# First two token tiles of a hybrid encoder layer: x transposed from float32, pieces in another order, tile 2's x columns projected inside the first mixer, 21 weight pieces cast straight into ring slots

## Chip, cores and metric

One Trainium2 chip, all 8 NeuronCores, one launch. Every core computes one of the 8 prompt streams and one of the 8 running streams with the same program; nothing passes between cores. The metric is device time in microseconds (us) of the slowest core, and a time is the median of several executions.

## What is computed

One layer with two token mixers side by side, then a SwiGLU network (reference, cut):

```python
proj = jnp.einsum('bld,de->ble', x, w_in)           # [z | x, B, C | dt | q | k | v]
xbc = jax.nn.silu(causal_conv4(xbc_with_history))   # width 4, per channel
y = ssd_scan(xs, dt, a, bm, cm, ssm_state)          # 8 heads x 64, 2 groups, state 128
y = gated_rms_norm(y + d_skip * xs, z, ssm_norm_w)
o = band_attention(q, k, v, slopes, sinks)          # own chunk of 64 and the two before
mix = concat(y, o) @ w_out
h = layer_norm(ALPHA * x + mix, ln1_g, ln1_b)
y = layer_norm(ALPHA * h + (silu(h @ w_gate) * (h @ w_up)) @ w_down, ln2_g, ln2_b)
```

Per core the prompt is 4096 rows of 1024, the sample (running stream) 64 rows. `w_in` has 2312 columns, `w_gate` and `w_up` 2816 each. All weights arrive in float32 and are used in bfloat16. Returned are y of both streams and the last convolution rows, SSD states, keys and values.

## The kernel before, in words

**Tiles.** t = 0 is the sample (64 rows, padded to one block of 128), t = 1 to 8 are the prompt's tiles of 512 rows (4 blocks b of 128). Tile 0 is worked together with tile 1.

**Items.** A list `ORDER` of items (stage, t, i) is written out by the program, and every engine walks the same list, doing its own part of each item, in order. Stages in a tile: `xt` (transpose x into `xT`, TensorE, emptied by ScalarE and VectorE in turn), projections `x`, `k`, `v`, `dt`, `kvo`, `q`, `z`; `cv` and `cs` (convolution taps on ScalarE and VectorE, SiLU on ScalarE); the mixer, software pipelined over blocks (`L`, `sc`, `fa`, `seg`, `MT`, `pv`, `ya`, `st`, `gn`, `bb`, `mt`, `oa`, `os`, `ob`), where `oa` is the output projection and `os`, `ob` the first layer norm; `ht` (transposes of h), `gu` (11 steps of gate and up), `dn` (down, 8 x 5 half units in tile 1), `la` and `lb` (second norm). `gu` and the convolution of the next tile alternate, as do `dn` and the next tile's mixer. In tile 1 there is no earlier tile to alternate with: the first projections, the first mixer and tile 2's projections run alone.

**Weights.** `wp` in HBM holds 43 pieces of 128 x 2048 float32 (1 MB): 0 and 1 are z, 2 and 3 q, 4 k and v, 5 to 8 x/B/C, 9 to 30 gate and up in turn, 31 to 42 down. The tiles use them from a ring of 6 SBUF slots (bfloat16, 512 KB each), loaded in the order of `LOADS`, load n into slot n % 6 after the piece of load n - 6 was used (`used`). A bfloat16 copy of every piece is kept in HBM scratch `wscr`; from tile 2 on SyncE loads the slots from it (`load`, L464). The first time every piece must be cast, which only GpSimd's DMA queue does:
- pieces 0 to 8: `load_cast` (L524) casts from `wp` into a slot, SyncE's `store` (L468) then writes the slot to `wscr`;
- pieces 9 to 42: `convert` (L502) casts from `wp` to `wscr`, HBM to HBM, as a transfer of 16 rows of 16384; then the slot is loaded. GpSimd issues ten of these right after the first input loads, then the six loads that are tile 2's first (`load_again`, L532), then twelve more, and one or two per `gu` step of tile 1.

**Inputs.** x is loaded twice: in bfloat16 by a casting transfer on GpSimd's queue into `xb` (the same memory as `hT`), for the transposes, and in float32 on SyncE's queue into `hb`, for the residual. For tile 1 the first are items `xb`, the second follow the nine stores.

**Warm matmuls.** In t < 2 `warm` (L647) puts matmuls without use ahead of four waits: 10 in `dtb`, 3 in `ya`, 4 in `st`, 5 in `mt`. `dense` gives projections the PSUM banks 0 to 3 in turn, `two` a pair of banks of 2 to 7.

**Aliases.** `PT`, `xdte` and `xsD` of the mixer lie in `xT`; `decay` and `MT` in `Upre` (`pre_ld`), the memory into which the x columns are projected. So the next tile's `xt` waits for the end of a mixer's use, and its x projection for the end of `ya`.

## Time and profile before

| what | value |
|---|---|
| median of 3 runs | 1707.55 us (1706.39 to 1708.84) |
| profiled execution, its own time | its span on the slowest core, 1703.7 us; the page gives no other figure for it |
| spans of the 8 cores in it | 1697.9 to 1703.7 us |
| median of all runs less that span | 3.85 us |
| TensorE busy / VectorE / ScalarE / GpSimd | 1574.3 / 975.6 / 600.9 / 491.8 us |
| mean granted TensorE clock, per core | 0.969 to 0.983 |
| HBM read, written | 257.49 MB, 39.87 MB |

The profile is of one core, the slowest. PE is TensorE, DVE VectorE, ACT ScalarE, POOL GpSimd, SP SyncE. Busy time counts compute instructions, not waits or DMA issues. q0 is the DMA queue that GpSimd feeds, q1 the one that SyncE feeds; both run on the same 16 DMA engines. A row's bracket says how long the engine was idle before it and what ended that.

### The profile page before, as it was taken

How to read it: one execution, taken by the hardware profiler on the slowest of the kernel's cores; microseconds unless marked ns; L12 is line 12 of the kernel's file. 1: busy time of each engine (PE TensorE's matmuls, PEld its weight loads, DVE VectorE, ACT ScalarE, POOL GpSimd, SP SyncE). 2: the span in 40 equal slices, each digit the busy share in tenths (PEclk: the TensorE clock that was granted, in tenths of full speed). 3: DMA queues.
4: the chain of work that ended last, by engine and by line, in shares of the span. 5: the costliest groups of instructions: out<-in, count | busy, mean ns of one | idle time of the engine just before them, and what ended most of it. 6: DMA issues, size and time to landing. Idle time of an engine off the chain costs nothing.

```text
span 1703.7 us, 32205 instructions; the slowest of 8 cores (1697.9 to 1703.7 us)
## 1 busy us (share of the span) xinstructions
PE 1574.3 (92%) x11118; PEld 956.5 (56%) x11118; DVE 975.6 (57%) x1503; ACT 600.9 (35%) x974; POOL 491.8 (29%) x517
## 2 busy tenths in 40 slices
PE   3778779999999999999999999999999999997996
PEld 2444535577546764576546754576446764575455
DVE  2638237384575847485566747485656737486114
ACT  2455313342433342343433443343333443343210
POOL 1222023010740147001820146011810155012803
PEclk9889989999999999999999999999999999998998
DMA  9899979922546235623555255613553245512533
GB/s 185 188 157 179 123 173 198 208 69 100 181 157 180 72 137 186 203 83 115 183 169 144 72 172 175 192 69 125 186 195 106 80 163 177 169 69 81 198 118 118
DMA packets 68376, 249.43 MB, mean 146 GB/s; under 512 B 8310, under 2 KB 8566, under 8 KB 67484
## 3 DMA queue, kind: packets, MB, share of 16 engines
q1 hardware_dynamic: 54368, 193.71, 35.4%
q0 software_dynamic: 13552, 53.11, 17.2%
q8 instruction: 96, 1.57, 0.4%
q14 instruction: 60, 0.49, 0.1%
q10 hardware_dynamic: 300, 0.55, 0.1%
HBM read 257.49 MB, written 39.87 MB: 175 GB/s over the span
## 4 chain that ended last, share of the span: by engine, by line
PE 81%; DVE 6%; DMA 5%; issue 4%; ACT 2%; POOL 1%; DVEq 0%; ACTq 0%; SPq 0%; POOLq 0%
PE bank L879 35%; PE bank L911 16%; PE bank L700 8%; PE bank L849 6%; PE bank L687 3%; DMA sb_slot<-wscr 3%; PE bank L858 2%; DMA sb_hT<-x 1%; PE bank L773 1%; PE bank L758 1%; PE bank L762 1%; DVE sb_F L1201 1%; PE bank L793 1%; PE bank L719 1%; PE bank L666 1%
## 5 line engine op out<-in xcount | busy, mean ns | idle before, releaser
L879 PE MATMUL bank<-sb_hT,sb_slot 128*128 128x512 bf16 x2816 | 610.7, 379 | 3.0 <-DVE sb_hT L1346 1.4
L879 PEld LDWEIGHTS bank<-sb_hT,sb_slot 128*128 128x128 bf16 x2816 | 274.6, 98 | 333.1 <-issue 4.1
L911 PE MATMUL bank<-sb_slot,sb_act 128*128 128x256 bf16 x2816 | 332.6, 274 | 5.7 <-DVE sb_act L1366 3.2
L911 PEld LDWEIGHTS bank<-sb_slot,sb_act 128*128 128x128 bf16 x2816 | 273.2, 99 | 52.4 <-issue 13.0
L1366 DVE TENSOR_TENSOR sb_act<-sb_sgf,bank 128x512 bf16<-128x512 f32 x176 | 118.3, 684 | 260.7 <-PE bank L879 248.8
L1201 DVE SCALAR_TENSOR_TENSOR sb_F<-sb_pre,sb_cf,sb_F 128x512 f32<-128x512 bf16 x192 | 243.4, 1269 | 19.5 <-ACT sb_F L1000 6.1
L1101 ACT ACTIVATE sb_sgf<-bank 128x512 f32<-128x512 f32 x176 | 105.1, 597 | 405.7 <-PE bank L879 365.1
L700 PE MATMUL bank<-sb_xT,sb_slot 128*128 128x512 bf16 x768 | 178.5, 390 | 27.5 <-DMA sb_slot<-wscr 16.4
L514 POOL TENSOR_TENSOR sb_hb<-sb_hb,sb_cf 128x1024 f32<-128x1024 f32 x61 | 152.1, 2493 | 25.6 <-ACT sb_hb L1112 24.9
L516 POOL TENSOR_TENSOR sb_hb<-sb_hb,sb_cf 128x1024 f32<-128x1024 f32 x61 | 151.9, 2490 | 9.0 <-POOL sb_hb L514 0.4
L700 PEld LDWEIGHTS bank<-sb_xT,sb_slot 128*128 128x128 bf16 x768 | 76.2, 100 | 118.9 <-issue 38.0
L849 PE MATMUL bank<-sb_wout,sb_mix 128*128 128x512 bf16 x528 | 119.3, 379 | 0.7 <-DVE sb_sgf L1281 0.5
L584 POOL TENSOR_SCALAR sb_rms<-sb_rss 128x2 f32<-128x2 f32 x33 | 6.3, 191 | 386.0 <-ACT sb_gn L1073 386.0
L506 POOL TENSOR_SCALAR sb_l_ve<-sb_l_mv 128x1 f32<-128x1 f32 x66 | 15.9, 241 | 346.5 <-DVE sb_l_mv L1138 345.3
L1337 DVE SCALAR_TENSOR_TENSOR sb_hb<-sb_hb,bank 128x1024 f32<-128x1024 f32 x32 | 39.1, 1221 | 94.9 <-PE bank L849 94.9
L1381 DVE SCALAR_TENSOR_TENSOR sb_hb<-sb_hb,bank 128x256 f32<-128x256 f32 x128 | 52.8, 416 | 60.2 <-PE bank L911 59.6
L537 POOL DMA_DIRECT2D sb_hT<-x x32 | 17.4, 554 | 236.0 <-PE bank L879 236.0
L849 PEld LDWEIGHTS bank<-sb_wout,sb_mix 128*128 128x128 bf16 x528 | 51.5, 98 | 57.3 <-issue 2.1
L1136 DVE BATCH_NORM_STATS2 sb_l_st<-sb_hb 128x6 f32<-128x512 f32 x128 | 81.7, 680 | 1.5 <-issue 1.1
L1193 DVE CAST sb_pre<-bank 128x512 bf16<-128x512 f32 x32 | 22.1, 692 | 99.9 <-PE bank L700 99.9
L1031 ACT ACTIVATE sb_xT<-bank 128x1024 bf16<-128x1024 f32 x64 | 65.7, 1026 | 11.1 <-PE bank L762 11.0
L1079 ACT COPY sb_mix<-bank 128x1024 bf16<-128x1024 bf16 x33 | 33.3, 1010 | 101.9 <-PE bank L840 101.9
(215 smaller groups left out, 1828.9 us busy)
## 6 DMA issues: line engine op xcount, KB each, us to landing
sb_slot<-wscr SPq DMA_DIRECT2D x297, 512.0 KB, 4.2
sb_hb<-x SPq DMA_DIRECT2D x32, 512.0 KB, 9.7
y<-sb_hb POOLq DMA_DIRECT2D x32, 512.0 KB, 4.0
wscr<-wp POOLq DMA_DIRECT2D x30, 512.0 KB, 67.5
sb_slot<-wscr SPq DMA_DIRECT2D x32, 384.0 KB, 5.0
sb_hT<-x POOLq DMA_DIRECT2D x32, 256.0 KB, 8.5
sb_slot<-wp POOLq DMA_DIRECT2D x9, 512.0 KB, 23.0
wscr<-sb_slot SPq DMA_DIRECT2D x9, 512.0 KB, 9.9
```

The costliest lines, as they stand in the source:

```text
L514: e.tensor_tensor(out=dst[:], in0=dst[:], in1=cfc(gcol, 1024), op=ALU.mult).then_inc(mine, 1)
L516: e.tensor_tensor(out=dst[:], in0=dst[:], in1=cfc(bcol, 1024), op=ALU.add).then_inc(mine, 1)
L700: m = e.matmul(pt[:, 0:T], sl[:, kc, cols(cc)], xT[:, kc, :] if t else xT_s[:, kc, :], start=kc == 0, stop=kc == 7)
L849: m = e.matmul(bank(k + dh), mix[par][:, kc, :], wout[:, kc, dh * 512:(dh + 1) * 512], start=kc == 0, stop=kc == 7)
L879: m = e.matmul(pt, sl[:, kc, cols(jj)], hT[:, kc, :], start=kc == 0, stop=kc == 7)
L911: m = e.matmul(pt[:, 0:256], act_b[:, f, cols(b)], w_, start=f == 0, stop=f == 21)
L1031: e.activation(out=PT[g].rearrange("p a b -> p (a b)"), in_=pair(k), func=AF.Exp, scale=0.125).then_inc(EV[("sc", t, i)][0], 1)
L1101: e.activation(out=sg[jj], in_=bank(BK[("gu", t, j, 0)]), func=AF.Silu).then_inc(EV[("gu", t, j, 0)][0], 1)
L1136: e.bn_stats(out=s["st"][:, hh * 6:(hh + 1) * 6], in_=src[:, hh * 512:(hh + 1) * 512]).then_inc(mine, 1)
L1201: e.scalar_tensor_tensor(out=acc[a][:, 0:T], in0=pre_of(t)[:, i, k:k + T], scalar=cf[:, CW + i * 4 + k:CW + i * 4 + k + 1], in1=acc[a][:, ...
L1366: e.tensor_tensor(out=act_b[:, j, :], in0=sg[jj], in1=bank(BK[("gu", t, j, 1)]), op=ALU.mult).then_inc(EV[("gu", t, j, 1)][0], 1)
L1381: e.scalar_tensor_tensor(out=h, in0=h, scalar=ALPHA, in1=bank(BK[("dn", t, u)])[0:p1, 0:256], op0=ALU.mult, op1=ALU.add).then_inc(EV[("dn" ...
```

## The change

- **x in float32.** The transposes of tiles 0 and 1 read `hbS` and `hb[1]` in float32, with the float32 identity, into PSUM pairs; the casting loads of tile 1 and of the sample are gone. SyncE issues the identity, the sample, tile 1's x and the constants first, and the nine stores after.
- **Input pieces in a row.** `w0`: GpSimd issues all nine `load_cast`, `wdt`, `w_out` and tile 2's bfloat16 x, and no `convert` after them.
- **Order in tile 1's projections.** z before q; the convolution items are spread over k, v, z and q instead of following x at once; banks rotate over 8 instead of 4 for t < 2.
- **Tile 2 in the first mixer.** `xt` of tile 2, `hal` and eight half projections `xc` (8 matmuls of 512 columns each) stand before `st`, `ya` and `mt`; the warm matmuls of these three are gone (the ten of `dtb` stay). Tile 2's own projections are then k, v, dt, q, z. `PT`, `xdte`, `xsD`, `decay` and `MT` of t < 2 lie in `hb[0]`, and tile 2's float32 x, which goes there, waits for the first mixer's end.
- **Weights.** Only 13 pieces (`AHEAD`: 9, 11, ... 29 and then 10 and 12) are converted HBM to HBM, issued during the first mixer (`cvt`). The other 21 are cast by GpSimd straight into their slot when it is free (`ld`, right behind the last use of the slot's old piece in `ORDER`), and SyncE then writes the slot to `wscr` (`keep`). A slot is only overwritten when its copy is written (`all_kept`).

```diff
-FIRST = (5, 6, 7, 8, 4, 2, 3, 0, 1)
+FIRST = (5, 6, 7, 8, 4, 0, 1, 2, 3)
+SECOND = (5, 6, 7, 8, 4, 2, 3, 0, 1)
+AHEAD = tuple(range(P_G, P_D, 2)) + (P_G + 1, P_G + 3)
...
+        early = [h[:].bitcast(BF16) for h in (hb[0][0], hb[0][1], hb[0][3])]
+        decay_e = hb[0][2][:].rearrange("p (h l) -> p h l", h=8)
...
+            def conv_of(c):
+                return [("cv", 0, c)] + ([("cs", 1, c - 1)] if c else []) + [("cv", 1, c), ("cs", 0, c)]
+
+            out = [("kvh", 1, 0), ("hal", 0, 0), ("hal", 1, 0)] + both("x", 0)
+            out += both("x", 1) + conv_of(0) + both("x", 2) + conv_of(1) + both("x", 3) + conv_of(2)
+            out += both("k") + conv_of(3) + both("v") + [("dt", 1, 0), ("ini", 0, 0), ("kvo", 0, 0)] + conv_of(4)
+            out += both("z", 0) + conv_of(5) + both("z", 1) + conv_of(6) + both("q", 0) + conv_of(7)
+            out += [("halo", 0, 0), ("halo", 1, 0), ("cs", 1, 7)] + both("q", 1)
...
+                if t == 1:
+                    ahead = [("cvt", 1, w) for w in AHEAD]
+                    ORDER += ahead[:2]
+                    ahead = ahead[2:]
+                    between = [[("xt", 2, 0), ("xt", 2, 1)], [("xt", 2, 2), ("xt", 2, 3), ("hal", 2, 0)]]
+                    between += [[("xc", 2, c)] for c in range(8)]
+                    mixed = []
+                    for item in main:
+                        if item[0] in ("st", "ya", "mt") and between:
+                            mixed += between.pop(0)
+                        mixed.append(item)
+                        if item[0] in ("seg", "bb", "os") and ahead:
+                            mixed.append(ahead.pop(0))
+                    main = mixed + sum(between, []) + ahead
...
+        for n in range(P_G, len(LOADS)):
+            if cast_here(n):
+                ORDER.insert(ORDER.index(last_use(*LOADS[n - RING])) + 1, ("ld", 1, n))
...
             def load(n):
                 t, w = LOADS[n]
                 e.wait_ge(*used(*LOADS[n - RING]))
-                if w < P_G:
-                    e.wait_ge(d_store[w], 16)
-                elif t == 1:
-                    e.wait_ge(d_conv[group(w)[0]], 16 * group(w)[1])
+                if cast_here(n - RING):
+                    e.wait_ge(*all_kept(LOADS[n - RING][1]))
+                if t == 2 or t == 1:
+                    e.wait_ge(*all_kept(w))
...
+            e.dma_start(out=cf[:, 0:128], in_=cf_d[:, 0:128]).then_inc(d_id, 16)
             e.dma_start(out=hbS[0:64, :], in_=xs_d[:, :]).then_inc(d_xs, 16)
             load_x(1)
+            e.dma_start(out=cf[:, 128:L1G], in_=cf_d[:, 128:L1G]).then_inc(d_cf, 16)
...
+                if not cast_here(n):
+                    load(n)
+                if n - 2 >= P_G and cast_here(n - 2):
+                    keep(n - 2)
...
+                if st == "w0":
+                    for n in range(RING):
+                        load_cast(n)
+                    e.dma_start(out=wdt[:].rearrange("p k c -> p (k c)"), in_=w_dt_d[:, :]).then_inc(d_wdt, 16)
+                    for n in range(RING, P_G):
+                        load_cast(n)
+                    e.dma_start(out=wout[:].rearrange("p k c -> p (k c)"), in_=w_out_d[:, :]).then_inc(d_wout, 16)
+                    load_rows(2)
...
+                elif st == "cvt":
+                    c = chunks(i) * 256
+                    e.dma_start(out=wscr[i][:, 0:c], in_=wp_d[i][:, 0:c]).then_inc(kept(i), 16)
+                elif st == "ld":
+                    load_cast(i)
...
+                    elif t == 1:
+                        for b in range(4):
+                            e.wait_ge(d_x[b], 16)
+                        for c in range(2):
+                            for b in range(4):
+                                m = e.transpose(pair(k)[:, cols(4 * c + b)], hb[1][b][:, cols(2 * i + c)], ident_f)
...
+                elif st == "xc":
+                    if i == 0:
+                        for c in range(4):
+                            e.wait_ge(*EV[("xt", t, c)])
+                    piece_here(e, t, P_X + i // 2)
+                    sl = slots[slot_of(t, P_X + i // 2)]
+                    pt = dense(("x", t, i), 1, 2)
+                    for kc in range(8):
+                        m = e.matmul(pt, sl[:, kc, cols(i % 2)], xT[:, kc, :], start=kc == 0, stop=kc == 7)
+                    m.then_inc(pe_x, 1)
```

**Where the instructions moved, 1.** GpSimd's queue, from the load of `w_out` to the first mixer's work. Before (L502 is the HBM to HBM conversion, L532 tile 2's first weight loads):

```order
L557 DMA sb_wout<-w_out 128x8192
L537 DMA sb_hT<-x 128x1024 [waits pe_xt]
L537 DMA sb_hT<-x 128x1024 x3
L502 DMA wscr<-wp 16x16384 x10
L532 DMA sb_slot<-wscr 128x2048 [waits pe_x,d_store8,d_store0]
L532 DMA sb_slot<-wscr 128x2048 [waits pe_kvo,d_store4,d_store1]
L532 DMA sb_slot<-wscr 128x2048 [waits pe_q,d_store2]
L532 DMA sb_slot<-wscr 128x2048 [waits pe_q,d_store3]
L532 DMA sb_slot<-wscr 128x2048 [waits pe_z,d_store0,d_store4]
L532 DMA sb_slot<-wscr 128x2048 [waits pe_z,d_store1,d_store5]
L502 DMA wscr<-wp 16x16384 x12
```

and in the changed program (L629 is the conversion):

```order
L622 DMA sb_wout<-w_out 128x8192
L611 DMA sb_hT<-x 128x1024 x4
L635 DMA k_s<-ck 16x512 [waits act_kvo]
L636 DMA v_s<-cv 16x512
L637 DMA k_s<-sb_kvtok 64x128
L638 DMA v_s<-sb_kvtok 64x128
L629 DMA wscr<-wp 16x16384 x3
L645 TENSOR_SCALAR sb_rms<-sb_rss 128x2 [waits act_sq]
L648 TENSOR_TENSOR sb_rrs<-sb_rms,sb_cf 128x2 [waits pool_rms]
L629 DMA wscr<-wp 16x16384 x2
```

The six weight loads went to SyncE's queue; 13 conversions stand spread over the mixer where 22 stood ahead of it.

**Where the instructions moved, 2.** TensorE in the first mixer, one of the steady blocks, from `st` to `ya`. Before (L647 is `warm`):

```order
L647 MATMUL bank<-sb_cb 128x512 x4
L821 MATMUL bank<-sb_xT,sb_Btok 128x256 x2
L773 MATMUL bank<-sb_Vt,sb_xT 128x65 x16
L758 MATMUL bank<-sb_uq,sb_kT 128x512
L762 MATMUL bank<-sb_cb 128x512
L758 MATMUL bank<-sb_uq,sb_kT 128x512
L762 MATMUL bank<-sb_cb 128x512
L647 MATMUL bank<-sb_cb 128x512 x5
L838 MATMUL bank<-sb_cb,sb_gn 128x128 x4
L840 MATMUL bank<-sb_cb,sb_att 128x128 x4
L647 MATMUL bank<-sb_cb 128x512 x3
L802 MATMUL bank<-sb_xT,sb_cb 128x512
```

Now (L783 is `xc`):

```order
L783 MATMUL bank<-sb_xT,sb_slot 128x512 x8
L896 MATMUL bank<-sb_hb,sb_Btok 128x256 x2
L852 MATMUL bank<-sb_Vt,sb_hb 128x65 x16
L837 MATMUL bank<-sb_uq,sb_kT 128x512
L841 MATMUL bank<-sb_cb 128x512
L837 MATMUL bank<-sb_uq,sb_kT 128x512
L841 MATMUL bank<-sb_cb 128x512
L783 MATMUL bank<-sb_xT,sb_slot 128x512 x8
L911 MATMUL bank<-sb_cb,sb_gn 128x128 x4
L913 MATMUL bank<-sb_cb,sb_att 128x128 x4
L783 MATMUL bank<-sb_xT,sb_slot 128x512 x8
L879 MATMUL bank<-sb_hb,sb_cb 128x512
```

Where 12 matmuls without use stood in a block, 24 of tile 2's projection stand; so it is in two blocks, 16 stand in the block ahead of them, the first two have `xt` there, and the last have nothing.

**Where the instructions moved, 3.** TensorE from the last output projection of tile 1 (L849, now L922) towards the first `gu`. L858, now L931, are the transposes `ht`, which wait for the last block's norm. Before:

```order
L849 MATMUL bank<-sb_wout,sb_mix 128x512 x16
L700 MATMUL bank<-sb_xT,sb_slot 128x512 x32
L712 MATMUL bank<-sb_xT,sb_slot 128x512 x8
L858 MATMUL bank<-sb_cf,sb_hb 128x128 x4
L719 MATMUL bank<-sb_slot,sb_xT 128x128 x32
```

Now:

```order
L922 MATMUL bank<-sb_wout,sb_mix 128x512 x16
L796 MATMUL bank<-sb_slot,sb_xT 128x128 x32
L811 MATMUL bank<-sb_wdt,sb_xT 128x8 x32
L931 MATMUL bank<-sb_cf,sb_hb 128x128 x8
L767 MATMUL bank<-sb_xT,sb_slot 128x512 x16
```

q (32 matmuls) and k stood between the output projection and the first `ht`; now only v and dt do, and q and z come after.

## Rows read from the trace of the kernel before

**Rows 1.** The page, part 3, SyncE's queue: packets, MB, share of 16 engines' span.
```profile
q1 hardware_dynamic: 54368, 193.71, 35.4%
```
**Rows 2.** Busy time by stage; PE, PEld, DVE, ACT, POOL, then PEclk, DMA share, GB/s.
```profile
0.00:28.10 28.10, 4.58 (x44) 4.13 (x45) 4.68 (x10) 4.44 (x6) 6.70 (x16) 1.00 0.93 176
28.10:96.15 68.05, 51.76 (x414) 34.07 (x412) 34.55 (x72) 29.73 (x61) 11.81 (x23) 0.87 0.94 191
96.15:176.50 80.35, 63.11 (x440) 32.32 (x438) 56.14 (x102) 45.93 (x99) 19.28 (x39) 0.90 1.02 163
176.50:238.90 62.40, 45.09 (x291) 25.79 (x290) 13.26 (x20) 14.74 (x20) 7.64 (x8) 0.85 0.95 140
238.90:325.20 86.30, 86.30 (x704) 44.72 (x704) 47.30 (x57) 25.14 (x47) 25.08 (x18) 1.00 0.85 198
```
**Rows 3.** TensorE's waits, 0 to 320 us: total, times, longest.
```profile
PE bank L700 <- DMA sb_slot<-wscr: 16.4, 3, 8.0
...
PE bank L700 <- ACT sb_act L979: 11.1, 3, 4.7
```
**Rows 4.** Timeline of TensorE, first transposes and projections.
```profile
24.46 3.62 PE L666 MATMUL bank<-sb_cb,sb_hT 128*128 128x128 bf16 x32 [13.44 <-DMA sb_hT<-x]
...
29.69 3.62 PE L700 MATMUL bank<-sb_xT,sb_slot 128*128 128x512 bf16 x16
```
**Rows 5.** Moved per DMA queue, 4 to 8 us, then 16 to 20 us: packets, MB, share of 16 engines.
```profile
q1 hardware_dynamic: 228, 0.74, 77.7%
...
q0 software_dynamic: 272, 0.52, 72.1%
q1 hardware_dynamic: 168, 0.49, 34.3%
```
**Rows 6.** VectorE's convolution taps, 28 to 97 us, grouped by form: busy us, mean ns.
```profile
L1201 DVE SCALAR_TENSOR_TENSOR sb_F<-sb_pre,sb_cf,sb_F 128x512 f32<-128x512 bf16 x24 | 17.7, 750 | 4.4 <-ACT sb_F L1000 2.8
L1201 DVE SCALAR_TENSOR_TENSOR sb_F<-sb_act,sb_cf,sb_F 128x128 f32<-128x128 bf16 x24 | 8.0, 349 | 1.7
```
**Rows 7.** Timeline of VectorE, the first pair of channels' taps.
```profile
34.02 2.42 DVE L1201 SCALAR_TENSOR_TENSOR sb_F<-sb_act,sb_cf,sb_F 128x128 f32<-128x128 bf16 x6
38.02 4.83 DVE L1201 SCALAR_TENSOR_TENSOR sb_F<-sb_pre,sb_cf,sb_F 128x512 f32<-128x512 bf16 x6 [1.57 <-ACT sb_F L1000]
```
**Rows 8.** Timeline of TensorE, the same step of two blocks of the first mixer.
```profile
132.13 0.81 PE L793 MATMUL bank<-sb_L,sb_mst_r 128*128 128x512 f32 x2
...
144.55 0.82 PE L793 MATMUL bank<-sb_L,sb_mst_r 128*128 128x512 f32 x2
```
**Rows 9.** The warm matmuls from 97 to 177 us: ns min/median/max, first and last start.
```profile
L647 PE MATMUL bank<-sb_cb x70: 376/379/634, 97.0 to 175.2; 128*128 128x512 bf16 x70
```
**Rows 10.** Timeline of TensorE, from tile 1's last output projection to the first `gu`.
```profile
184.18 3.62 PE L849 MATMUL bank<-sb_wout,sb_mix 128*128 128x512 bf16 x16
...
196.69 0.63 PE L858 MATMUL bank<-sb_cf,sb_hb 128*128 128x128 f32 x4 [0.26 <-ACT sb_hb L1084]
...
201.53 3.62 PE L700 MATMUL bank<-sb_xT,sb_slot 128*128 128x512 bf16 x16
...
213.61 6.22 PE L700 MATMUL bank<-sb_xT,sb_slot 128*128 128x512 bf16 x16 [8.02 <-DMA sb_slot<-wscr]
...
238.89 1.46 PE L879 MATMUL bank<-sb_hT,sb_slot 128*128 128x512 bf16 x6 [0.64 <-DMA sb_slot<-wscr]
```
**Rows 11.** GpSimd's queue, 24 to 30 us (slot casts alone), then 157 to 170 us (conversions alone).
```profile
q0 software_dynamic: 262, 0.96, 105.4%
...
q0 software_dynamic: 96, 1.40, 94.9%
```
**Rows 12.** Timeline of SyncE's DMA issues, the first slot loads after the stores.
```profile
181.00 113.39 SPq L464 DMA_DIRECT2D sb_slot<-wscr  x23
```
**Rows 13.** The nine slot casts of L524: issue to landing.
```profile
DMA to landing us min/median/max: 7.9/23.0/38.7
```
**Rows 14.** The page, part 5: GpSimd's first of two passes over a block's rows in `ha` and `lb`.
```profile
L514 POOL TENSOR_TENSOR sb_hb<-sb_hb,sb_cf 128x1024 f32<-128x1024 f32 x61 | 152.1, 2493 | 25.6 <-ACT sb_hb L1112 24.9
```

248 lines of the change are left out of this document (128 added, 120 removed).

## The prediction, made before the changed kernel ran

> **What bounds the kernel now.** I read the busy time by stage first, because the change touches only the first two tiles. The reader should see five stages [rows 2]: until tile 1's first projections (28.1 us), those projections (68.05 us), the first mixer (80.35 us), tile 2's projections and the `ht` transposes (62.4 us), and eleven `gu` steps (86.3 us, 7.85 each). TensorE is busy 4.6, 51.8, 63.1, 45.1 and 86.3 us in them, and its granted clock is 0.87, 0.90 and 0.85 of full in the middle three and 1.00 in the last. The DMA engines are 0.85 to 1.02 busy throughout. So `gu` is TensorE's own pace, and what stands ahead of it, 238.9 us, is mostly waiting. Nothing after tile 1's down projection is changed, so the sum is about these stages.
>
> Second, TensorE's waits [rows 3]: 16.4 us in three waits for slot loads, 11.1 us for ScalarE's `x` copies, which stand behind the convolution. Third, where the loads are late: SyncE issues its first slot load at 181.0 us [rows 12], and the matmuls on it start at 213.61 [rows 10], 32.6 us later. In that time GpSimd's queue works off HBM to HBM conversions. Fourth, prices by queue [rows 11]: casts into slots alone moved 0.96 MB in 6 us, so a piece of 0.524 MB costs 3.28 us of all 16 engines; conversions alone moved 1.40 MB in 13 us, 4.87 us a piece. A plain load or store by SyncE's queue costs 35.4% of 1703.7 us over 193.71 MB [rows 1], 1.63 us a piece.
>
> **The change, stage by stage.** Limits of a measurement: 0.2% of this kernel is 3.4 us.
>
> *Start.* Tile 1's x came in bfloat16 and the transposes began at 24.46 us [rows 4]. Now 2.1 MB of float32, 0.26 MB of the sample and 0.06 MB of identity come first on SyncE's queue. That queue moved 0.74 MB in 4 us while nearly alone, and 0.49 MB in 4 us when GpSimd's queue was in full work [rows 5]. With data from about 3 us and the other queue coming in at 7: 0.9 MB by then, the other 1.5 MB at 0.12 MB/us, 12.5 us, so x is there at about 19.5 us, and the constants (`cf`, 0.5 MB, for which both emptying engines wait) at 24. 32 transposes took 3.62 us in bfloat16 and should take that to twice that in float32; they run while `cf` lands. One more copy out of PSUM, and the first x projection starts at 26.5 (24 to 33) instead of 28.1: **-1.6**.
>
> *Tile 1's projections.* The convolution was serial with TensorE: x by pairs of channels, each waiting for its copies. Now x runs ahead on 8 banks. TensorE's 51.8 us of work, at 0.87 clock, should fit in 46 to 51.8. VectorE is the longer: the taps of one pair of channels are 2.42 and 4.83 us with their gaps [rows 7], four pairs 29.0; its busy time in this stage is 34.55 [rows 2], of which the taps are 25.7 [rows 6], so 8.9 is other work. That is 37.9 us, of which it can do little before two x projections of both tiles are through (10.4 us: twice 3.5 and the sample's). Add 2 to 3 us of handing to and from ScalarE: 50 us, from 26.5 to 76.5, where it took 68.05: **-18**. Ends: -13 if pieces are late (nine casts at 3.28, nine stores at 1.63 and 3.9 MB of inputs are 56 us of the engines from 3 us on, so the last piece is there at 59 to 66 and is needed at about 68), -20 if the hands are free.
>
> *First mixer.* A steady block takes 144.55 - 132.13 = 12.42 us [rows 8], and TensorE is idle for less than 1 of it, with 12 warm matmuls in it. Their durations overlap [rows 9]; by start to start 12 are 2.6 us. Three `xc` are 24 matmuls, 5.2 us. So a block with three of them takes 12.4 to 15, the last two blocks may give 1 to 2.6 each, and the transposes `xt` move from the end, where they cost 3 to 4 us, to the first blocks, where TensorE waits anyway. VectorE gets four copies more (0.7 each) and 56.14 of 80.35 us are in use; it has room. Sum: +5, -3, -4, **-2** (-8 to +6). The conversions' issues are half a microsecond each on GpSimd, whose work here is small.
>
> *After the mixer.* Tile 2's x, from 201.53 to 238.89 with its waits [rows 10], goes, less four `ht` and the sample's in between (2.1 us): -35.3. But between the last output projection (ended 187.64) and the first `ht` (196.69) stood q and k, 9 us; the `ht` start was set by ScalarE's norm, with 0.26 us of idle. Now v and dt, 2.6 us, stand there, then `ht`, and q and z behind it. Up to 6.4 us become idle; I take 5, as VectorE no longer has two q copies in that chain. **-30.5**.
>
> *`gu` and down of tile 1.* Per step: a slot cast 3.28, its store and a load 1.63 each, 6.5 of 7.85 us. The cast is issued when step i is through and needed at i+3, 15.7 us later; the shortest landing of a slot cast was 7.9 us [rows 13], and GpSimd's two passes over a block's rows in between (2.5 each [rows 14]) delay an issue by up to 5. That holds. At the end tile 2's x (2.1 MB, 6.8 us) and two down casts per step come in: 6.6 + 3.3 us and more per 7.85. I expect about 3 us of waiting at the first down pieces: **+3** (0 to 12).
>
> Sum: -1.6 - 18 - 2 - 30.5 + 3 = **-49** on a span of 1703.7. The runs' median stands 3.85 us above that span; the change touches nothing outside it, so 1707.55 - 49 = **1658.5 us**.
>
> **Does DMA allow it?** `gu` should start at 76.5 + 78.4 + 31.9 = 187. By then the engines must have moved nine slot casts (29.5), `w_out` and tile 2's x (3.1 MB out, 19.7), inputs (3.9 MB, 12), `cf` rows (2.1 MB, 6.5), nine stores (14.7), eleven loads (18) and thirteen conversions (63): 163 us. It fits with some 20 to spare. Before, 22 conversions and more were in front of the same point.
>
> **The clock.** The granted clock was 0.90 in the mixer with the warm matmuls. The Trainium skill ("TensorE: Matmul & The Clock Gate", Part 4: PE-mode transpose) says that transposes do not count as work for the clock as matmuls do, which speaks against putting `xt` in place of warm matmuls in the first blocks. No row here separates the two. By that rule the first two blocks would run at 1.2 GHz instead of 2.4; what it could do is the third rival.
>
> **Rivals.**
> 1. *Loads late behind conversions* (15%). Conversions are still issued through the mixer, and one SyncE load took 32.6 us behind them. Here w2 and w3 (q's pieces) and the 2 MB of `cf` rows ahead of them are issued in that time, and both pieces 10 and 12, converted last, are needed by the first two `gu` steps. If two such loads follow one another from about 80 us on, behind 20 us of `cf` rows, q's second piece lands at 165 to 185, where q wants it at about 168: q waits up to 15 us, and `gu` 5 more for its own pieces: -29, **1678.5**. Against it: only 13 conversions, and 20 us of slack. The Trainium skill ("DMA: Bandwidth & Descriptors", Queues, rings and completion order) says that an engine takes a whole packet of descriptors from one queue before it turns to the other; by that, a load would wait for one or two conversions only, some 10 us. The 32.6 us speak against it here, so I leave this rival its chance.
> 2. *The engines are the bound, and bytes count* (4%). If a conversion and a cast cost the same when both queues are full, the change takes away only 1.2 MB of casting x loads (7 us) and the start is otherwise as long: **1701**. Against it: 3.28 against 4.87.
> 3. *The clock falls in the mixer* (5%). TensorE's own work in a block is 12.4 less 2.6 of warm matmuls and some 1 of idle time, 8.8 us. If two blocks ran at 1.2 GHz, that would double, and all or half of it would show: +9 to +18, **1672**.
> 4. *Casts come too late in `gu`* (5%), the side that is slower. A slot cast has 15.7 us. If it takes L us, a step takes L/2. The median landing in the first stage was 23.0 us and the longest 38.7 [rows 13], both with six queued at once. At 23.0: steps of 11.5, 9 of them, +33, 1688. To undo the gain of 52, a step must take 7.85 + 5.8, L = 27.3 us; at 30 us: +64, down pieces not counted, **1720**. It decides from 27.3 us on. Against it: one or two casts are in the queue at a time, not six.
>
> **Numbers.** My forecast, with its bounds, 71%: 1645 to 1672. Rival 1 15%, rival 2 4% (half of that within 0.2%), rival 3 5%, rival 4 5% (4 of them slower than before). The range 1644 to 1682 takes the forecast nearly whole and rivals 1 and 3 and leaves out about a fifth. Faster by over 0.2%: 94%; within 0.2%: 2%; slower: 4%.
>
> **What would show it.** Right: first x matmul at 25 to 29 us; scores of the first mixer at 74 to 80; no wait for slots at `xc`; a gap of 4 to 6 us before the first `ht`; the first `gu` at 182 to 194; eleven steps in 86 to 89 us; conversions all landed before the first `gu`. Wrong: waits on slots at q, z or the first `gu` (rival 1), a clock under 0.85 in the mixer (rival 3), `gu` steps over 8.5 us (rival 4), first transposes after 26 us (the queue's share at the start is smaller than rows 5 say). A difference that arises after tile 1's down projection would mean that I missed something altogether.

## The result, and the profile after

The changed kernel takes **1691.94 us** (median of 4 executions, 1690.16 to 1692.74), the kernel before 1707.09 on the same chip (four executions): a ratio of 0.9902, 95% interval 0.9886 to 0.9919. That is 15.2 us faster, where 49 had been forecast; the forecast range, 1644 to 1682, does not hold it. Each profiled execution is compared with the other by its slowest core: core 5 before, core 1 after, span 1688.6. In some executions of most kernels below one die ran at a lower granted clock and took longer; so spans and stages in the table below are medians over the cores with a mean clock of 0.977 or more.

First the stages, cut where those of [rows 2] were cut (same columns; the last ends at tile 2's scores):

```profile
0.00:40.30 40.30, 9.03 (x40) 8.26 (x41) 4.29 (x9) 4.42 (x6) 4.05 (x11) 1.00 0.94 213
40.30:101.41 61.11, 48.02 (x415) 33.12 (x414) 35.22 (x72) 28.84 (x61) 7.82 (x15) 0.89 0.92 177
101.41:183.45 82.04, 64.44 (x441) 33.52 (x442) 57.96 (x104) 47.25 (x102) 13.61 (x29) 0.90 0.79 142
183.45:216.90 33.45, 28.80 (x228) 19.72 (x225) 10.51 (x19) 11.79 (x15) 2.13 (x6) 0.90 0.21 69
216.90:304.37 87.47, 86.40 (x706) 44.76 (x704) 51.96 (x58) 26.52 (x50) 32.21 (x23) 1.00 0.88 193
```

The reader should see one large gain, 62.4 to 33.45 us behind the mixer, as forecast; a smaller one in tile 1's projections, 68.05 to 61.11 where 50 was forecast; and a start that is 12.2 us longer instead of 1.6 shorter. From tile 2's scores to tile 3's `z` it is 91.6 us where the kernel before had 85.9. The rest of the span differs by 1.2 us (1291.4 before, 1292.6 now).

TensorE's waits, 0 to 320 us (total, times, longest), against [rows 3]:

```profile
PE bank L726 <- DMA sb_hb<-x: 19.0, 1, 19.0
...
PE bank L742 <- DVE sb_act L1248: 5.9, 1, 5.9
PE bank L911 <- DVE sb_gn L1394: 5.7, 3, 2.8
PE bank L984 <- DMA sb_slot<-wp: 5.6, 2, 4.6
PE bank L739 <- ACT sb_act L1037: 5.0, 1, 5.0
PE bank L931 <- ACT sb_hb L1162: 4.7, 1, 4.7
```

The waits for slots loaded from `wscr` and for ScalarE's x copies are gone. The wait for tile 1's x (L726) grew from 13.4 us [rows 4] to 19.0. New are two in the middle of the projections (L739, L742), a longer one ahead of the first `ht` (L931; 0.26 us in [rows 10]) and one for casts of down pieces (L984).

**The start.** TensorE's timeline, then ScalarE's:

```profile
28.88 3.65 PE L726 MATMUL bank<-sb_cf,sb_hb 128*128 128x128 f32 x16 [19.02 <-DMA sb_hb<-x]
36.86 3.65 PE L726 MATMUL bank<-sb_cf,sb_hb 128*128 128x128 f32 x16 [4.33 <-ACT sb_act L1004]
40.30 1.46 PE L767 MATMUL bank<-sb_act,sb_slot 128*128 128x128 bf16 x16
```

```profile
33.68 1.28 ACT L994 ACT_TABLE_LOAD   x1 [33.68 <-DMA sb_cf<-cf]
34.98 0.21 ACT L994 ACTIVATE sb_Ab<-sb_cf 128x8 f32<-128x8 f32 x1
35.09 0.19 ACT L995 ACTIVATE sb_esink<-sb_cf 128x8 f32<-128x8 f32 x1
35.19 0.99 ACT L1004 CAST sb_act<-bank 128x1024 bf16<-128x1024 f32 x1
```

x was there at 28.9, not at 19.5, and the constants behind it at 33.7, not at 24. Only then could ScalarE empty a bank, so the second half of the transposes and the projection stood. Two things made x late. The first is the head start: I had counted 0.9 MB on SyncE's queue by 7 us, and it moved little more than a third of that (packets, MB, share of 16 engines, 0 to 7 us):

```profile
q1 hardware_dynamic: 224, 0.33, 39.3%
```

From 4 to 8 us it moved 0.20 MB where it had moved 0.74 [rows 5], while GpSimd's queue moved 0.37 MB, the first line, where the kernel before had the second:

```profile
q0 software_dynamic: 91, 0.37, 57.4%
...
q0 software_dynamic: 53, 0.11, 20.2%
```

The 16 engines together were busy for 0.76 of those 4 us, so part of the time went to nobody; why is not shown. The second is the share behind that. The two queues from 8 to 12 us:

```profile
q0 software_dynamic: 116, 0.41, 70.6%
q1 hardware_dynamic: 99, 0.41, 30.3%
```

Both move 0.41 MB in 4 us (0.42 and 0.41 from 16 to 20 us). I had taken 0.49 for SyncE's queue from [rows 5]. Of the 215 packets 16 are under 512 bytes and the others have some 4 KB, so the two queues moved about as many packets of one size, and SyncE's x got half of what moved. The Trainium skill ("DMA: Bandwidth & Descriptors", Queues, rings and completion order) says that an engine turns from one queue to the next after a packet; the equal 0.41 MB are in line with it.

**Tile 1's projections.** ScalarE's timeline:

```profile
59.08 0.37 ACT L1059 COPY sb_act<-bank 32x256 f32<-32x256 f32 x1
59.84 8.85 ACTq L1063 DMA_DIRECT2D conv_s<-sb_act  x1
68.79 0.59 ACT L1052 CAST sb_pre<-bank 128x512 bf16<-128x512 f32 x1 [9.34 <-issue]
```

The issue of one small write, `conv_s`, holds ScalarE for 8.85 us. In the kernel before the same issue took 0.50 to 0.58 us on the eight cores, here 5.5 to 8.9. It stands among the instructions of the engine that starts every channel's taps and empties half of the banks. TensorE waits behind it:

```profile
66.80 0.34 PE L811 MATMUL bank<-sb_wdt,sb_act 128*128 128x8 bf16 x8
72.11 0.45 PE L739 MATMUL bank<-sb_cf,sb_kvtok 128*128 128x128 f32 x1 [4.97 <-ACT sb_act L1037]
78.41 1.09 PE L742 MATMUL bank<-sb_cf,sb_sbuf_s 128*128 128x128 f32 x4 [5.85 <-DVE sb_act L1248]
```

**Behind the mixer, and tile 1's down.** TensorE, in two stretches of its timeline:

```profile
190.42 0.94 PE L811 MATMUL bank<-sb_wdt,sb_xT 128*128 128x8 bf16 x32
196.02 1.94 PE L931 MATMUL bank<-sb_cf,sb_hb 128*128 128x128 f32 x8 [4.66 <-ACT sb_hb L1162]
197.75 5.51 PE L767 MATMUL bank<-sb_xT,sb_slot 128*128 128x512 bf16 x16
...
306.39 1.36 PE L984 MATMUL bank<-sb_slot,sb_act 128*128 128x256 bf16 x11 [0.99 <-DMA sb_slot<-wp]
312.31 4.85 PE L984 MATMUL bank<-sb_slot,sb_act 128*128 128x256 bf16 x22 [4.56 <-DMA sb_slot<-wp]
```

The gap before the first `ht` is 4.7 us (forecast 5). Behind it 8 transposes of `ht` take 1.94 us where the next eight take 1.04, and 16 matmuls of q take 5.51 us where they take 3.6 at full clock, 2.8 more together; the granted clock is 0.60 of full in this stretch (columns as in the stages: PEclk is the third from the right):

```profile
196.00:203.00 7.00, 6.98 (x24) 3.75 (x25) 0.81 (x1) 1.36 (x2) 0.00 (x0) 0.60 0.00 0
```

TensorE had been idle for those 4.7 us just before, and ran the stretch partly at 1.2 and partly at 2.4 GHz. The first down pieces come 5.6 us late in all, and the 22 matmuls behind the wait take 4.85 us (2.57 at the next unit).

### The profile page after: what moved, and what is told of

It reads as the page before. It is cut to its first block, busy times and chain, and to the rows that moved or that the text cites. A ratio compares the mean times of both kernels' runs of the same rounds, so it can differ in the third digit from the quotient of the medians.

```text
span 1688.6 us, 32081 instructions; the slowest of 8 cores (1677.9 to 1688.6 us)
## 1 busy us (share of the span) xinstructions
PE 1560.1 (92%) x11058; PEld 954.5 (57%) x11058; DVE 978.6 (58%) x1502; ACT 598.9 (35%) x974; POOL 485.8 (29%) x506
## 3 DMA queue, kind: packets, MB, share of 16 engines
q0 software_dynamic: 13936, 48.78, 15.7%
## 4 chain that ended last, share of the span: by engine, by line
PE 83%; DVE 6%; issue 4%; DMA 3%; ACT 2%; POOL 1%; ACTq 1%; SPq 0%; DVEq 0%; POOLq 0%
PE bank L952 36%; PE bank L984 16%; PE bank L767 8%; PE bank L922 6%; PE bank L754 3%; PE bank L931 2%; DMA sb_cf<-cf 2%; PE bank L852 1%; DMA sb_slot<-wp 1%; PE bank L837 1%; PE bank L841 1%; PE bank L796 1%; PE bank L872 1%; DVE sb_l_st L1213 1%; PE bank L783 1%
## 5 line engine op out<-in xcount | busy, mean ns | idle before, releaser
L984 PE MATMUL bank<-sb_slot,sb_act 128*128 128x256 bf16 x2816 | 332.5, 274 | 12.3 <-DMA sb_slot<-wp 5.6
L984 PEld LDWEIGHTS bank<-sb_slot,sb_act 128*128 128x128 bf16 x2816 | 272.6, 98 | 59.3 <-issue 20.2
L1282 DVE SCALAR_TENSOR_TENSOR sb_F<-sb_pre,sb_cf,sb_F 128x512 f32<-128x512 bf16 x192 | 248.1, 1292 | 16.9 <-ACT sb_F L1078 3.3
L767 PE MATMUL bank<-sb_xT,sb_slot 128*128 128x512 bf16 x704 | 158.4, 382 | 0.0
L922 PE MATMUL bank<-sb_wout,sb_mix 128*128 128x512 bf16 x528 | 120.6, 382 | 1.5 <-DVE sb_sgf L1362 1.5
L767 PEld LDWEIGHTS bank<-sb_xT,sb_slot 128*128 128x128 bf16 x704 | 69.2, 98 | 79.7 <-issue 2.5
L1418 DVE SCALAR_TENSOR_TENSOR sb_hb<-sb_hb,bank 128x1024 f32<-128x1024 f32 x32 | 39.1, 1221 | 86.7 <-PE bank L922 86.7
L922 PEld LDWEIGHTS bank<-sb_wout,sb_mix 128*128 128x128 bf16 x528 | 51.6, 98 | 59.7 <-issue 5.2
L611 POOL DMA_DIRECT2D sb_hT<-x x28 | 15.3, 558 | 221.0 <-PE bank L952 221.0
L1109 ACT ACTIVATE sb_xT<-bank 128x1024 bf16<-128x1024 f32 x56 | 57.6, 1028 | 11.1 <-PE bank L841 11.0
L1274 DVE CAST sb_pre<-bank 128x512 bf16<-128x512 f32 x28 | 19.4, 692 | 70.4 <-PE bank L767 70.4
```

The lines of the kernel that those rows point to most:

```text
L767: m = e.matmul(pt[:, 0:T], sl[:, kc, cols(cc)], xT[:, kc, :] if t else xT_s[:, kc, :], start=kc == 0, stop=kc == 7)
L922: m = e.matmul(bank(k + dh), mix[par][:, kc, :], wout[:, kc, dh * 512:(dh + 1) * 512], start=kc == 0, stop=kc == 7)
L984: m = e.matmul(pt[:, 0:256], act_b[:, f, cols(b)], w_, start=f == 0, stop=f == 21)
L1109: e.activation(out=PT_of(t, g).rearrange("p a b -> p (a b)"), in_=pair(k), func=AF.Exp, scale=0.125).then_inc(EV[("sc", t, i)][0], 1)
L1282: e.scalar_tensor_tensor(out=acc[a][:, 0:T], in0=pre_of(t)[:, i, k:k + T], scalar=cf[:, CW + i * 4 + k:CW + i * 4 + k + 1], in1=acc[a][:, ...
```

## The experiments

Beside the ratio the table has the median span over all executions of a kernel. The experiments were measured in five groups, each with the kernel before beside it (e1 to e4, e5 to e8, e9 to e11, e12, e13 to e15), and the kernel before had 1700.8, 1698.4, 1702.5, 1700.9 and 1702.2 in them. So between groups, and against the changed kernel, which was measured by itself, a difference under some 4 us means nothing. The stages are medians of the profiled execution: the first x matmul; from there to the mixer's scores; to the first `gu`; from tile 2's scores to tile 3's `z`. The eleven `gu` steps took 87.5 in the median of every kernel.

| kernel | first x | projections | to first gu | down, mixer 2 | median span | ratio to before (95%) |
|---|---|---|---|---|---|---|
| before | 26.8 | 68.5 | 141.5 | 83.8 | 1700.8 | 1 |
| changed | 39.9 | 60.6 | 116.0 | 90.4 | 1687.1 | 0.9902 (0.9886-0.9919) |
| e1_conv_issue | 39.4 | 53.8 | 118.7 | 89.4 | 1680.5 | 0.9943 (0.9886-1.0) |
| e2_const_first | 37.8 | 60.1 | 116.1 | 91.2 | 1684.1 | 0.9846 (0.9758-0.9933) |
| e3_hold | 27.0 | 59.7 | 116.6 | 90.6 | 1672.1 | 0.9789 (0.9721-0.9858) |
| e4_x_bf16 | 25.3 | 59.0 | 116.3 | 91.0 | 1671.8 | 0.9881 (0.9769-0.9993) |
| e5_down_single | 39.6 | 60.8 | 115.9 | 91.3 | 1685.8 | 0.9972 (0.9931-1.0014) |
| e6_down_ahead | 38.8 | 60.3 | 115.7 | 83.7 | 1680.2 | 0.9914 (0.986-0.9968) |
| e7_spread | 39.1 | 60.7 | 116.7 | 90.9 | 1686.2 | 0.9978 (0.9933-1.0023) |
| e8_bf16_convsp | 25.3 | 52.9 | 122.7 | 89.8 | 1667.8 | 0.9905 (0.9884-0.9926) |
| e9_all | 27.3 | 53.7 | 116.2 | 83.5 | 1661.2 | 0.9757 (0.9739-0.9774) |
| e10_all_rows | 27.4 | 53.0 | 116.0 | 83.7 | 1660.7 | 0.9752 (0.9738-0.9766) |
| e11_bf16_xlate | 26.0 | 53.2 | 116.2 | 90.5 | 1668.9 | 0.9805 (0.9789-0.9821) |
| e12_q_first | 27.1 | 53.0 | 108.6 | 83.5 | 1654.0 | 0.9735 (0.9647-0.9822) |
| e15_q_rows | 27.6 | 52.9 | 109.2 | 83.7 | 1654.2 | 0.9710 (0.9698-0.9723) |

Where an interval is wide, as for e1_conv_issue (0.9886 to 1.0) or e4_x_bf16, the stage columns carry the verdict, not the ratio.

**The issue of conv_s moved (e1_conv_issue).** ScalarE, in the mixer:
```
+                    if t == 1 and i == 1:
+                        e.wait_ge(*EV[("tail", 0, 3)])
+                        e.dma_start(out=convs_d[:, :], in_=tail_s[61:64, :]).then_inc(d_tail, 16)
```


> The changed kernel, with one DMA issue moved: ScalarE's write of conv_s (L1063), whose issue took 8.85 us at 59.84 in the changed kernel's profile, is issued by ScalarE at the L step of block 1 of the first mixer instead, where no tap waits for ScalarE. Theory A (this issue stalls ScalarE, through it the taps on VectorE and through them the projections): first scores of the first mixer at 93 to 95 instead of 101.4, whole time 1683 to 1686 (changed kernel: 1691.9). Theory B (VectorE's taps or the pieces set the pace anyway, the stall is covered): first scores within 2 us of 101.4, time 1690 to 1692. Theory C (the issue takes as long wherever it stands): an issue of 5 to 9 us in the mixer, first scores at 94, mixer 85 instead of 82, time 1687 to 1690.

The projections are 6.8 us shorter: A's part. But the stretch behind grows on two of the four cores in the table, and there C is half right. The issue at its new place on core 3, then on core 1 (ns min/median/max, first and last start):

```profile
L1119 ACTq DMA_DIRECT2D conv_s<-sb_act x1: 4421/4421/4421, 121.7 to 121.7; - x1
```

```profile
L1119 ACTq DMA_DIRECT2D conv_s<-sb_act x1: 472/472/472, 120.8 to 120.8; - x1
```

Cores 0 and 3 pay 3.5 and 4.4 us and their stretch to `gu` is 121.0 and 122.8; cores 1 and 2 pay 0.5 and have 116.4. (On the other four it is 0.5 twice, 3.2 and 5.0.) So the issue is dear by circumstance, and the place for it is an engine that nobody waits for.

**The constants ahead of x (e2_const_first).**
```
+            e.dma_start(out=cf[:, 128:L1G], in_=cf_d[:, 128:L1G]).then_inc(d_cf, 16)
             load_x(1)
-            e.dma_start(out=cf[:, 128:L1G], in_=cf_d[:, 128:L1G]).then_inc(d_cf, 16)
```


> The changed kernel, with the constants (cf from column 128, about 0.46 MB) issued ahead of the four blocks of tile 1's x instead of behind them. Theory A (the start is set by the last of x and constants to land on SyncE's queue, and both emptying engines wait for the constants): x lands some 3 to 4 us later, at 32 to 33, but the copies need not wait for the constants, so the first x matmul stands at 36 to 38 instead of 40.3 and the time is 2 to 4 us lower, 1688 to 1690. Theory B (the pieces or VectorE set the end of the projections, not their start): the first x matmul is earlier as well, the first scores stay at 100 to 102, and the time at 1691 to 1693.

The first x matmul is 2.1 us earlier, the projections keep their length, and the span is 3.0 us shorter. The stages say A; the span alone would not, as kernels differ by as much between groups. The order on the queue is worth little.

**GpSimd holds back seven casts until x is there (e3_hold).**
```
-                    for n in range(RING):
+                    for n in range(2):
+                        load_cast(n)
+                    for b in range(4):
+                        e.wait_ge(d_x[b], 16)
+                    for n in range(2, RING):
                         load_cast(n)
```


> The changed kernel, with GpSimd issuing two slot casts, then waiting until the four blocks of tile 1's x have landed, and only then issuing the other seven. Theory A (at the start the two queues move the same bytes in the same time, so the casts take half of the engines away from x, and that set the start): x lands at 17 to 21 us instead of 28.9, the constants at 22 to 25, the first x matmul stands at 25 to 29 instead of 40.3; if the projections behind it keep their 61 us, the time is 11 to 15 us lower, 1677 to 1681. Theory B (the pieces are then what is late): the first x matmul stands as early, but x or k waits for slots, and at most a third of the gain is left at the first scores: 1688 to 1692. Theory C (the queue gives x no more when alone): x lands after 26 us, time 1690 to 1696.

TensorE, core 0:

```profile
18.78 3.65 PE L730 MATMUL bank<-sb_cf,sb_hb 128*128 128x128 f32 x16 [10.31 <-DMA sb_hb<-x]
23.50 3.65 PE L730 MATMUL bank<-sb_cf,sb_hb 128*128 128x128 f32 x16 [1.07 <-ACT sb_act L1008]
26.94 1.36 PE L771 MATMUL bank<-sb_act,sb_slot 128*128 128x128 bf16 x16
```

x lands at 18.8, the projection starts at 26.9, the projections keep their length, none of their pieces is late, and the span is 15.0 us shorter: A, at its upper end. This is the largest part of the miss, and it is in what shares the engines with x, not in float32 as such. It puts right the share and not the head start: two casts still go ahead.

**x in bfloat16 again (e4_x_bf16).** Tile 1's x by GpSimd behind the first cast, its float32 rows behind the stores (not shown: `cb` is loaded ahead of `cf`):
```
+                    load_cast(0)
+                    load_rows(1)
+                    for n in range(1, RING):
...
+            for n in range(1, P_G):
+                keep(n)
+            load_x(1)
```


> The changed kernel, with tile 1's x for the transposes loaded in bfloat16 by GpSimd's queue again (behind the first slot cast), transposed in bfloat16, and its float32 rows loaded behind the nine stores; the sample's x stays in float32. This undoes one part of the change. Theory A (the float32 x on the shared queues costs the 14 us by which the start was missed): first x matmul at 27 to 30 instead of 40.3, first scores some 8 to 12 us earlier, time 1680 to 1684. Theory B (x in front of the pieces is only a matter of order, the sum of bytes sets when x and four pieces are there): first x matmul at 28 to 32, but waits for pieces behind it, first scores within 4 us of 101.4, time 1688 to 1692.

First x matmul at 25.3, earlier than A's 27 to 30; the scores came 16 us earlier and the span is 15.3 us shorter: A, and more than it said. To undo this part of the change gives as much as to keep it and hold the casts back.

**Down pieces (e5_down_single, e6_down_ahead).** Semaphores of their own, then three more conversions:
```
-                          40 + (w - P_D) // 3 if w >= P_D
+                          40 + w - P_D if w >= P_D
```
```
-AHEAD = tuple(range(P_G, P_D, 2)) + (P_G + 1, P_G + 3)
+AHEAD = tuple(range(P_G, P_D, 2)) + (P_G + 1, P_G + 3, P_D, P_D + 1, P_D + 2)
```


> The changed kernel, with a semaphore of its own for each of tile 1's twelve down pieces kept in HBM, where one stood for three. Before a slot is cast into again, GpSimd then waits for the store of the one piece that was in it, and no longer for all three of its group. From the scores of tile 2 to tile 3's z the changed kernel takes 87.9 to 92.2 us by core (median 91.4 of eight), the kernel before 83.5 to 85.9. Theory A (the wait for the group's stores delays casts of down pieces): 2 to 5 us less in that stretch, time 1687 to 1690. Theory B (the first two down pieces are late, and they are cast behind gu pieces' stores, whose semaphores stay shared; or the bytes of tile 2's x and the casts are what takes the time): the stretch stays at 88 to 92, and the time within 1 us of 1691.9.

> The changed kernel, with the first three down pieces added to the conversions from HBM to HBM that GpSimd issues during the first mixer (16 instead of 13), so that tile 1 fetches these three by SyncE's plain loads. Theory A (the casts into slots at the turn from gu to down are what is late, and the engines have room in the mixer): no wait for a slot at the first down pieces, the stretch from the scores of tile 2 to tile 3's z 4 to 6 us shorter (86 to 87 for 91.4), the first gu no later than 217, time 1686 to 1688. Theory B (three more conversions, 14.6 us of all engines by 4.87 each, make q's, z's or the first gu's pieces late): waits for slots at q, z or the first gu, gu 3 to 10 us later, time 1690 to 1698.

The semaphores did nothing (91.3 for 90.4 us in that stretch), which is B: GpSimd's waits for stores from 217 to 320 us total 29.8 us in the changed kernel and 31.0 here. The three conversions took the stretch to 83.7, what the kernel before had, with no wait at q, z or `gu`; the wait at the first down pieces on core 3, 300 to 400 us, where the changed kernel has 5.6 (on the other seven none is over 1.5):

```profile
PE bank L984 <- DMA sb_slot<-wscr: 0.2, 1, 0.2
```

Against e5_down_single and e7_spread of the same group the median span is 5.8 us shorter (1680.2 for 1686.0): A in e6_down_ahead, and the room in the mixer that the prediction counted was there.

**Two xc a block instead of three (e7_spread).**
```
-                        if item[0] in ("st", "ya", "mt") and between:
+                        if item[0] in ("st", "mt") and between:
```


> The changed kernel, with tile 2's x projection spread by two pieces of work a block over the mixer (in front of st and mt) instead of three (in front of st, ya and mt too). The changed kernel's blocks with three xc take 14.0 to 14.3 us, its mixer 82.0 in all. Theory A (a block's end is set by TensorE's own work, so where the xc stand is no matter): mixer 81 to 83, time 1690 to 1693. Theory B (three xc come in the way of the chain from the scores to the state, and two fit in beside it): blocks of 12.5 to 13.5 us, mixer 78 to 80, time 1687 to 1690. Theory C (the last block then carries more, without cover): mixer 83 to 86, time 1693 to 1696.

1686.2 against 1685.8 of e5_down_single, the stretch to `gu` 116.7 for 116.0: A.

**Two fixes together (e8_bf16_convsp), and x rows later (e11_bf16_xlate).** e4_x_bf16 with, in SyncE's program behind the stores:
```
+            e.wait_ge(*EV[("tail", 0, 3)])
+            e.dma_start(out=convs_d[:, :], in_=tail_s[61:64, :]).then_inc(d_tail, 16)
```


> Tile 1's x in bfloat16 by GpSimd's queue as in e4_x_bf16, and the write of conv_s issued by SyncE behind its nine stores instead of by ScalarE. Theory A (the late start and ScalarE's stall by the issue are two separate losses, the second one 6.6 us by the spans of e1_conv_issue): first x matmul at 26 to 28, first scores at 77 to 79 where e4_x_bf16 had 85.0, all 6 to 9 us off its time: 1668 to 1671. Theory B (with x there early the pieces come next: PE waits for slots instead of for ScalarE): first scores at 81 to 85, waits for slots in x, k or z, time 1673 to 1677.

The first scores came at 77.6 to 79.8 us, within 1 to 3.3 of the forecast's 76.5, as A said, and yet the median span is 4.0 us shorter, no more than groups differ by, and not 6 to 9; its fastest execution took 1684.1 us, where A had 1668 to 1671. On three cores the stretch to `gu` stayed at 115 to 116, on the other five it was 128 to 139. Four of these five waited 9.8 to 11.5 us for the slot at the first `xc`; the fifth (core 3) did not, its granted clock was 0.74 from 80 to 195 us where core 0 had 0.91. (The later expectations, of e9_all and e11_bf16_xlate, speak of five cores that waited; it was four.) SyncE's issues on core 1, then the matmuls:

```profile
60.98 2.44 SPq L545 DMA_DIRECT2D sb_hb<-x  x4
63.53 0.38 SPq L560 DMA_DIRECT2D conv_s<-sb_act  x1
64.12 14.34 SPq L528 DMA_DIRECT2D sb_slot<-wscr  x5
```

```profile
119.09 3.57 PE L782 MATMUL bank<-sb_xT,sb_slot 128*128 128x512 bf16 x8 [11.55 <-DMA sb_slot<-wscr]
```

The mixer was early enough to ask for tile 2's x pieces before they were there, which neither theory had. They stood behind 2.1 MB of rows (L545). e11_bf16_xlate puts those behind four of the loads:
```
+                if n == load_no[(2, SECOND[4])]:
+                    load_x(1)
```


> As e8_bf16_convsp, with tile 1's float32 rows (load_x(1), 2.1 MB) issued by SyncE behind the first four of tile 2's loads instead of in front of them. Theory A (they were what stood in front of tile 2's x pieces and made the first xc wait 11.5 us on five cores): no wait for a slot at xc on any core, first scores at 78 to 80, first gu at 193 to 196 on all cores, time 1663 to 1667 (e8_bf16_convsp: its best cores 1661 to 1666, the others 1680 to 1682). Theory B (the conversions and casts on GpSimd's queue are what makes them late): the wait at xc stays at 5 to 12 us on some cores, time 1675 to 1685.

No slot wait was left up to the first `gu` (four cores waited 0.5 to 1.4 us for x instead), the first `gu` stands at 193.5 to 198.0 on all cores: A in the cause. Its time, 1673.9, missed A's 1663 to 1667. A had left out the late down pieces: that stretch is 90.5 us, where the best core of e8_bf16_convsp had 85.7.

**The three fixes together (e9_all), and cf's rows later (e10_all_rows).** e3_hold, conv_s by SyncE, e6_down_ahead; then
```
-                if n == load_no[(2, SECOND[5])]:
+                if n == load_no[(1, P_G)]:
```


> The three single edits together on the changed kernel: GpSimd waits for tile 1's x behind two casts (as in e3_hold), conv_s is written by SyncE behind its nine stores (as in e8_bf16_convsp), three down pieces are converted ahead (as in e6_down_ahead). Theory A (three separate losses; singly they took 15.0, 6.6 and 6.9 us off the median span of the cores at full clock): first x matmul at 27 to 28, first scores at 80 to 82, first gu at 195 to 198, the stretch from the scores of tile 2 to tile 3's z 83.5 to 85, time 1660 to 1666. Theory B (an early mixer asks for tile 2's x pieces before the engines can bring them, whatever the queue held in front: e8_bf16_convsp waited 11.5 us at the first xc on five of eight cores): a wait for a slot of 5 to 15 us at xc, time 1668 to 1676. What would go against B: in e8_bf16_convsp tile 1's float32 rows, 2.1 MB, stood on SyncE's queue right in front of those pieces, and here they don't.

> As e9_all, and the 2 MB of rows of cf, which SyncE issued in front of the last four of tile 2's nine loads, are issued behind all nine. Theory A (these loads have room, the rows are in nobody's way): time within 1 us of e9_all. Theory B (with three more conversions q's and z's pieces land late behind the rows): waits for slots at q or z in e9_all of 2 to 8 us that are gone here, and as much less time.

1664.97 us (median of four executions), 25.9 less than the changed kernel by the median span, where the single edits add up to 27.4 (15.0, 6.6 by e1_conv_issue, 5.8): A. No slot wait on any core up to the first `gu`. The rows of `cf` were in nobody's way there (0.5 us): A.

**q into the gap (e12_q_first), with cf's rows later (e15_q_rows).** e9_all, and
```
+            elif t == 2:
+                ORDER += interleave(proj[:4], left, 1) + proj[4:5] + interleave(proj[5:-1], side[len(left):]) + proj[-1:]
```


> As e9_all, with the first q piece of tile 2 projected before the first ht transpose instead of behind it. In e9_all TensorE waits 4.7 us for ScalarE's norm of block 0 in front of that ht. Theory A (TensorE is the bound from there to the first gu but for this gap, and q's 16 matmuls, 3.6 us at full clock and 5.5 at half, fill it): the gap is below 1 us, the stretch from the first mixer's scores to the first gu is 112.5 to 114 instead of 116.1, time 1661 to 1663. Theory B (the copies of q on ScalarE and VectorE then delay the norms or the copies of ht, or the clock stays low longer): the idle time moves to the second to fourth ht, the stretch is 115 to 117, time 1664 to 1666.

TensorE, core 1:

```profile
168.47 0.94 PE L819 MATMUL bank<-sb_wdt,sb_xT 128*128 128x8 bf16 x32
169.27 7.07 PE L775 MATMUL bank<-sb_xT,sb_slot 128*128 128x512 bf16 x32
176.17 1.91 PE L939 MATMUL bank<-sb_cf,sb_hb 128*128 128x128 f32 x16
177.92 3.66 PE L762 MATMUL bank<-sb_slot,sb_xT 128*128 128x256 bf16 x32
```

Both q pieces went ahead of the first `ht`, where the text before the run had counted on one. The gap is gone, and so is the lower clock behind it: 32 matmuls of q take 7.07 us, 3.5 for 16. The stretch fell by 7.6 us to 108.6, more than A's 2 to 3.6, and the span by 7.2. The only execution with no core under 0.977 took 1657.6. On core 0 a slot wait of 4.4 us came up at q's second piece. The stages of core 1, to be read beside those of the changed kernel (the third is mixer and all up to `gu`, the fifth from tile 2's scores to tile 3's `z`):

```profile
0.00:25.85 25.85, 7.40 (x41) 6.63 (x42) 4.30 (x9) 4.06 (x6) 4.06 (x11) 1.00 0.91 237
25.85:78.78 52.93, 47.27 (x415) 32.28 (x413) 35.08 (x72) 29.18 (x62) 7.82 (x15) 0.97 1.02 198
78.78:187.40 108.62, 89.80 (x666) 52.03 (x667) 68.41 (x122) 59.01 (x117) 17.94 (x38) 0.92 1.00 165
187.40:274.87 87.47, 86.40 (x707) 44.78 (x705) 50.13 (x58) 26.64 (x50) 30.83 (x21) 1.00 0.80 206
274.87:358.37 83.50, 80.77 (x744) 62.52 (x745) 56.34 (x104) 29.62 (x48) 13.84 (x29) 1.00 0.55 131
```

> As e12_q_first, with the 2 MB of rows of cf issued behind all nine of tile 2's loads instead of in front of the last four. In e12_q_first one core of those at full clock (core 0) waited 4.4 us for the slot of q's second piece, the others did not. Theory A (the rows ahead of q's piece make it late there): no wait for a slot at q, time 1655 to 1657. Theory B (the conversions do it, the rows only move the delay): such a wait on one core or more stays, time 1657 to 1659.

No core waits at q any more, as A says, but seven wait 0.4 to 3.1 us at the first `gu`. The span is the same (1654.2 for 1654.0), and the five executions with no core under 0.977 took 1658.0 in the median, which is B's time. So neither theory is right whole: the delay moved. The DMA engines are busy 1.02 and 1.00 of the second and third stage above; that they now set the pace is my reading and was not tested. Its ratio has a tight interval: 0.9710 of the kernel before, 0.9698 to 0.9723.

**Why the issue is slow (e13_pool_later, e14_sp_later).** One wait each: GpSimd's `e.wait_ge(d_tail, 16)` ahead of the cast of `w_out`, and SyncE's ahead of its fifth store.

> The changed kernel, with GpSimd waiting for conv_s to be written before it issues the cast of w_out and tile 2's rows, which it issued at 57.7 to 60.3 us, just ahead of ScalarE's issue of 8.85 us at 59.84. Theory A (what holds up ScalarE's issue is the work that GpSimd's queue has just been given): the issue takes 0.5 to 1 us here. Theory B (it is SyncE's queue, full with nine stores and the inputs): it takes 5 to 9 us as before. The time says little, since the rows come later too.

> The changed kernel, with SyncE waiting for conv_s to be written before its fifth to ninth stores. Theory A (GpSimd's queue holds up ScalarE's issue): the issue takes 5 to 9 us as before. Theory B (SyncE's queue does): it takes 0.5 to 1 us here. If it is long in this run and in e13_pool_later, it is the load of the engines by both, and neither queue alone explains it.

The issue took 6.1 to 6.8 us on the eight cores of the first and 6.1 to 9.1 on those of the second. So neither the transfers that GpSimd had just been given nor SyncE's last five stores are the cause alone. (GpSimd's ninth slot cast was under way in both, which neither edit took away; but in the kernel before it was too on five cores, and there the issue took no longer than 0.54 us.) Plain load of the engines, which I had put down for this outcome, doesn't explain it either: when the issue started, 14 or 15 earlier transfers had not landed in the kernel before, 7 or 8 in the changed one, and 2 or 3 in e13_pool_later. Here are the issue on core 0 of e14_sp_later, and what moved from 58 to 64 us, in 40 slices:

```profile
L1065 ACTq DMA_DIRECT2D conv_s<-sb_act x1: 8167/8167/8167, 60.7 to 60.7; - x1
```

```profile
DMA  3000000000000000009858799999999989592999
GB/s 55 0 0 0 0 0 0 0 0 0 0 0 0 0 0 0 0 0 137 109 82 137 137 191 191 191 246 191 246 191 191 191 109 218 82 191 55 137 246 218
```

For 2.5 us ahead of the issue the engines moved nothing. The cause of the long issue stays open; its cost does not.

## Why the prediction was wrong, by its own steps

On the profiled cores the misses are 13.8 us at the start, 11.1 in the projections, 3.7 in the first mixer, 1.5 behind it, 2.7 in `gu` and down and 1.2 in the rest: 34.0, where the span was forecast at 1654.7 (1703.7 - 49) and came to 1688.6.

- **Start: failed, and the largest miss.** The step is the rate of SyncE's queue, "0.9 MB by then, the other 1.5 MB at 0.12 MB/us". It had moved 0.33 MB by 7 us, not 0.9, and then 0.41 MB in 4 us, 0.10 MB/us. The 0.9 had taken the other queue to come in at 7 us, as in the kernel before; here it had moved 0.37 MB by 8 us. And the transposes didn't all run while `cf` landed: their banks wait for ScalarE, which waits for `cf`. The bound of 33 us was too tight for 40.3. The prediction's own sign for this step, first transposes after 26 us, was there: 28.88. e3_hold shows what the shared engines cost, 15.0 us; how much of the head start was lost by the engines standing still is open.
- **Tile 1's projections: failed by a missing term.** 61.1 us for 50. The sum had VectorE's taps, TensorE's work and handing over, and nothing for ScalarE's DMA issue, which had taken half a microsecond in the kernel before. It took 8.85 (e1_conv_issue: 6.8 us of the stretch). With it away the stretch is 52.9 to 53.8 (e1, e8, e9, e12, e15), so the sum itself was 3 to 4 us short. Two waits that it did not have are left, in e1_conv_issue (core 1) as in e12_q_first (core 0): 3.4 us for VectorE ahead of the transposes of the states (`ini`) and 2.3 for ScalarE's last copy of q. No run took them away. The scores of e8_bf16_convsp came within 1.1 to 3.3 us of the forecast's 76.5, helped by a start that was 1.2 us early.
- **First mixer: small miss.** 82.0 for 78.4. The terms were +5, -3 and -4. Blocks with three `xc` took 14.0 and 14.3 us, inside the 12.4 to 15 and together 3.4 us more than the two in their place before. What follows them is 3.7 us shorter (15.6 for 19.4), about the -4 for `xt` alone, so the -3 for the last two blocks is what wasn't there: they wait for VectorE's `gn` (2.5 and 2.8 us) where the warm matmuls had stood. And ahead of them the sum had nothing for `xt` in the first blocks: up to the step of [rows 8] it was 38.0 us (139.43 - 101.41) where it had been 36.0 (132.13 - 96.15). The second pair of `xt` waits 2.6 us there for VectorE to empty a bank.
- **Behind the mixer: right.** 33.45 for 31.9, and the gap 4.7 for 5. What I had not priced is the lower clock behind the gap: `ht` and the first q took 2.8 us longer. Gap and clock add up to 7.5 us, and e12_q_first, which has neither, was 7.6 us shorter.
- **`gu` and down: mechanism right, size short.** Steps of 7.84, no wait; the first down pieces late, 5.6 us of waiting where about 3 was forecast, 5.7 in the stretch.

**The rivals.** Rival 1 did not happen in the changed kernel, whose mixer came 25 us later than forecast, so that the loads had that much more time. But it did not happen in e9_all either, where the scores came at 78.7 to 84.5 us, near the forecast, and 16 pieces were converted instead of 13: no slot wait up to the first `gu`. What did come were waits behind other transfers or earlier needs: 9.8 to 11.5 us at `xc` in e8_bf16_convsp, behind tile 1's float32 rows, as e11_bf16_xlate shows, and 4.4 at q on one core of e12_q_first, which asks for q sooner. Rival 2 fell: the DMA share is 0.79 in the mixer and 0.21 behind it. Rival 3 fell: the granted clock in the mixer is 0.90, as before [rows 2], and in its first part, in which `xt` took the place of warm matmuls, it is the same too (the step of [rows 8] ends the stretch; the changed kernel, then the one before):

```profile
101.41:139.43 38.02, 28.56 (x186) 14.96 (x187) 21.96 (x42) 21.44 (x48) 1.96 (x4) 0.82 0.65 158
...
96.15:132.13 35.98, 25.45 (x155) 12.50 (x153) 19.89 (x38) 19.76 (x46) 9.27 (x19) 0.81 1.05 156
```

By the Trainium skill ("TensorE: Matmul & The Clock Gate", Part 4: PE-mode transpose) transposes in the place of warm matmuls could have cost it; 0.82 for 0.81 doesn't show it. Rival 4 was seen only at its edge: no `gu` step was late, the first two down pieces were.

The total of the forecast was within reach, at 1657.6 us (e12_q_first, one execution) and 1658.0 (e15_q_rows), but only with four more edits and with five, one of which (q ahead of `ht`) the forecast had not counted on.

## What to carry to other kernels

Two DMA queues with work moved the same bytes here, so what is urgent was made early by holding back the other queue (15.0 us), and hardly by its place on its own (2.1 us). A DMA issue is an instruction of the engine that makes it: put it on an engine that nobody waits for, whatever it cost in an earlier trace. And when an early stage comes late, the needs behind it are late too and hide other waits; when it was mended, the wait at `xc` came out in e8_bf16_convsp, and after the next fix the one at q: look at every wait again after each fix.

## What the runs showed of the hardware that I had not expected

- One DMA issue by ScalarE of a 12 KB write held the engine for 5.5 to 8.9 us on all eight cores at about 60 us, 0.50 to 0.58 in the kernel before at the same time, and at 120 us 0.5 on four cores and 3.2 to 5.0 on the other four. SyncE had an issue of 7.86 us at 15.7 as well. Holding back GpSimd's next transfers or SyncE's last stores left it at 6.1 to 9.1 us.
- Two DMA queues with work moved 0.41 MB each in 4 us; with the other held back, x landed at 18.8 us instead of 28.9.
- An idle gap of TensorE of 4.7 us was followed by a granted clock of 0.60 and 16 matmuls at 5.51 us instead of 3.6; without the gap they took 3.5.
